# Every second expert weight unit loaded through ScalarE's DMA queue

## The diff under test

Of the units 12 to 71 of each layer (second quad up to the last pair) the odd ones are issued by ScalarE on its own DMA queue: those for the slots of w1 behind the Silu, those for the slots of w3 before the wait for the turned tokens, and those for the slots of w2 behind the copy. SyncE leaves them out. ScalarE's first six quads are written out instead of looped, since each unit has its own slot. Waits, sizes and bytes of the loads stay as they were.

```diff
+def on_act(i):
+    return QUAD_UNITS <= i < PAIR_UNITS * LAST_PAIR and i % 2 == 1
...
                 if i == EXPERT_SLOTS:
                     lead_loads()
+                if on_act(i):
+                    continue
                 sp.wait_ge(m.ring_used, g0 + i - EXPERT_SLOTS + 1)
...
         with sp.Fori(1, LAST_PAIR) as d:
-            for i in range(PAIR_UNITS):
+            for i in range(0, PAIR_UNITS, 2):
                 sp.wait_ge(m.ring_used, g0 + i - EXPERT_SLOTS + 1 + PAIR_UNITS * d)
                 expert_load(i, 2 * d + i // QUAD_UNITS, i % QUAD_UNITS)
...
-    def quad_of_experts(l, path, n, first=False):
+    def unit_loads(l, lo):
+        for i in range(lo, lo + 4):
+            if on_act(i):
+                quad, u = divmod(i, QUAD_UNITS)
+                slot = expert_slot(l, i)
+                act.wait_ge(m.ring_used, released(l, i - EXPERT_SLOTS))
+                act.dma_start(unit_tile(m.slots[slot], u), expert_unit(m, a, l, quad, u)).then_inc(
+                    m.ring_full[slot], 16)
+
+    def quad_of_experts(l, path, n, first=False, quad=None):
...
         fn(m.silu[:, :], bank[0][:, :], ACT.Silu).then_inc(e["silu_done"], 1)
+        if quad is not None:
+            unit_loads(l, QUAD_UNITS * quad + EXPERT_SLOTS)
         if first:
             copy_row(l, 2)
             copy_row(l, 3)
+        if quad is not None:
+            unit_loads(l, QUAD_UNITS * quad + EXPERT_SLOTS + 4)
         act.wait_ge(e["turned"], n + 1)
         act.copy(m.back[:, :, :], ...).then_inc(e["turned_copied"], 1)
+        if quad is not None:
+            unit_loads(l, QUAD_UNITS * quad + EXPERT_SLOTS + 8)
 
     def experts(l):
-        quad_of_experts(l, "first", QUADS * l, True)
-        with act.Fori(1, 2 * LAST_PAIR) as quad:
-            quad_of_experts(l, "first", quad + QUADS * l)
+        for quad in range(2 * LAST_PAIR):
+            quad_of_experts(l, "first", quad + QUADS * l, quad == 0, quad)
```

## The computation

```python
for l in range(DEPTH):
    ...
    h = rms_norm(x, norm1_g[l]) * (1.0 + scale1) + shift1
    mix = diff_fox_mixer(h, ...) if l % 2 == 0 else stick_breaking_mixer(h, ...)
    x = x + gate1 * mix
    h = rms_norm(x, norm2_g[l]) * (1.0 + scale2) + shift2
    x = x + gate2 * hier_moe(h, moe_w_gr[l], ..., moe_w1[l], moe_w3[l], moe_w2[l])

def hier_moe(h, w_gr, b_gr, w_er, b_er, w1, w3, w2):
    ...   # one group of four, the best two of its eight experts, and their gates
    for g in range(N_GROUPS):
        hid = (jax.nn.silu(jnp.einsum('nd,edf->nef', hf, w1[g]))
               * jnp.einsum('nd,edf->nef', hf, w3[g]))
        y = y + jnp.einsum('nef,efd->nd', hid * gate[:, g, :, None], w2[g])
```

## Baseline

| | before |
|---|---|
| median of 3 runs | 1237.12 us |
| span of the profiled execution | 1235.5 us |
| TensorE busy (matmul) | 907.1 us, 73% |
| ScalarE busy | 171.2 us, 14% |
| HBM read | 488.25 MB, 396 GB/s over the span |
| packets of SyncE's queue (q1) | 96.0% of 16 engines' span |
| packets of ScalarE's queue (q10) | 0.3% |
| chain that ended last | DMA 50%, PE 41%, DVE 5%, SPq 2% |

### One profiled run, no edit

The page is one execution under the profiler, slowest core; times in us unless marked ns, Lnnn a source line. Parts: engine busy times, 40 slices in busy tenths (PEclk is TensorE's granted clock), DMA queues, the critical chain, the costliest instruction groups (busy, mean ns, idle before and its releaser), DMA issues.

```text
span 1235.5 us, 13418 instructions
## 1 busy us (share of the span) xinstructions
PE 907.1 (73%) x5517; PEld 417.4 (34%) x5517; DVE 325.2 (26%) x644; ACT 171.2 (14%) x398; POOL 14.8 (1%) x81
## 2 busy tenths in 40 slices
PE   7999999656656556565889999966657565565578
PEld 3444445222222222122448664622222121222133
DVE  1578784101010101010127678501101010101011
ACT  2223413000000000000021455210000000000001
POOL 4000000000000000000000000000000000000000
PEclk9999999878787787878899999988778787877889
DMA  9998789999999999999999947899999999999998
GB/s 357 357 399 294 307 337 420 427 426 430 426 430 426 430 427 429 427 429 414 422 397 405 367 189 286 361 402 426 429 427 428 429 426 430 428 429 426 429 424 314
DMA packets 75670, 490.09 MB, mean 397 GB/s; under 512 B 18124, under 2 KB 18260, under 8 KB 48736
## 3 DMA queue, kind: packets, MB, share of 16 engines
q1 hardware_dynamic: 75312, 488.25, 96.0%
q10 hardware_dynamic: 304, 1.07, 0.3%
HBM read 488.25 MB, written 1.05 MB: 396 GB/s over the span
## 4 chain that ended last, share of the span: by engine, by line
DMA 50%; PE 41%; DVE 5%; SPq 2%; issue 1%; ACT 1%; DVEq 0%; ACTq 0%
DMA tokens<-in_moe_w_dram 47%; PE bank L1184 13%; PE bank L848 5%; PE bank L1257 4%; PE bank L903 4%; PE bank L1060 4%; DMA ring<-in_mod_w_dram 3%; SPq L522 2%; PE bank L1166 2%; DVE alone L1899 1%; PE bank L1209 1%; PE bank L756 1%; PE bank L987 1%; PE bank L971 1%; PE bank L1016 1%
## 5 line engine op out<-in xcount | busy, mean ns | idle before, releaser
L1184 PE MATMUL bank<-ring,region 128*32 128x512 f32 x1456 | 272.7, 691 | 154.8 <-DMA tokens<-in_moe_w_dram 85.5
L1257 PE MATMUL bank<-ring,region 128*32 128x512 f32 x704 | 127.1, 733 | 124.3 <-DMA ring<-in_moe_w_dram 72.9
L1184 PEld LDWEIGHTS bank<-ring,region 128*32 128x32 f32 x1456 | 67.4, 123 | 324.7 <-issue 278.7
L1184 PE MATMUL bank<-work,region 128*32 128x512 f32 x256 | 137.7, 693 | 0.0
L1184 PE MATMUL bank<-tokens,region 128*32 128x512 f32 x256 | 137.6, 693 | 0.0
L2353 DVE TENSOR_TENSOR region<-region,bank 128x512 f32<-128x512 f32 x16 | 11.0, 688 | 445.3 <-PE bank L1184 445.3
L848 PE MATMUL bank<-ring,tokens 128*128 128x512 f32 x256 | 114.3, 596 | 0.1
L1257 PEld LDWEIGHTS bank<-ring,region 128*32 128x32 f32 x704 | 33.6, 132 | 207.0 <-issue 188.1
L1477 ACT ACTIVATE region<-bank,shift,scale 128x128 f32<-128x128 f32 x64 | 24.1, 456 | 490.4 <-PE bank L1166 490.4
L2366 DVE TENSOR_TENSOR region<-bank,region 128x512 f32<-128x512 f32 (+1 forms) x34 | 22.4, 660 | 248.8 <-PE bank L1257 233.6
L1166 PEld LDWEIGHTS bank<-region,h 128*128 128x128 f32 x512 | 69.7, 216 | 44.6 <-issue 44.6
(11 more groups left out here) (308 smaller groups left out, 921.8 us busy)
## 6 DMA issues: line engine op xcount, KB each, us to landing
ring<-in_moe_w_dram SPq DMA_DIRECT2D x130, 2048.0 KB, 18.9
work<-in_moe_w_dram SPq DMA_DIRECT2D x22, 2048.0 KB, 23.9
tokens<-in_moe_w_dram SPq DMA_DIRECT2D x22, 2048.0 KB, 28.3
ring<-in_mod_w_dram SPq DMA_DIRECT2D x20, 2048.0 KB, 13.3
ring<-in_moe_w_dram SPq DMA_DIRECT2D x8, 1536.0 KB, 14.2
ring<-in_moe_w_dram SPq DMA_DIRECT2D x10, 1024.0 KB, 14.1
ring<-in_od_w_in_dram SPq DMA_DIRECT2D x5, 2048.0 KB, 19.2
ring<-in_mod_w_dram SPq DMA_DIRECT2D x8, 1024.0 KB, 14.4
```

Of the source, the lines that this page charges most:

```text
L1184: last = pe.matmul(bank[which][32 * j:32 * j + 32, :], m.seated[:, k, 32 * j:32 * j + 32], weights(4 * which + j, k * FE), start=(k == 0), ...
L1257: last = pe.matmul(bank[half][32 * j:32 * j + 32, :], m.hidT[:, c, 32 * j:32 * j + 32], weights(8 + j, c * D + half * COL), start=(c == 0) ...
```

## A guess before measuring

The prediction took the DMA to bound the expert stages. Its only counted term was a 4 us gain, a tenth of about 40 us, from filled dips in the rate, giving 1233 us, range 1215 to 1246.

## On the chip

The edit hardly moved the run time (+0.26%).

| | before | after |
|---|---|---|
| median of 22 runs each | 1237.91 us | 1240.78 us |
| lowest to highest | 1234.91 to 1243.58 us | 1238.04 to 1243.87 us |
| ratio after / before, 95% interval | | 1.0026 [1.0018, 1.0034] |
| span of the profiled execution | 1235.5 us | 1238.7 us |

A forecast was written before the change was run, and what follows sets the result against it.

The forecast's parts named there:

- What bounds the stage: Expert stages: the DMA bounds the time, one queue's packets filling 100.5% of the sixteen engines' time at 428 GB/s.
- SyncE's issue time: Expert loads: the 0.33 us per issue that SyncE saves lies behind a full queue and is worth nothing.
- ScalarE's lateness: Loads on ScalarE's queue: delay by one Silu and two row copies in a first quad, small against 10 us idle.
- the one queue never runs empty: Expert stages: about two units are still on their way when SyncE issues the next four loads.
- The rate: Expert loads: a second queue fills a tenth of the dips, 4 us of about 40 us gained.
- On the path only the rate can change: Expert groups: arrival order inside a group does not matter, since TensorE waits for all four units; no size of its own.
- strongest way to a longer time: Start of each layer: units 13 and 15 overtake 8 to 11, delaying a group up to 9.8 us; about 1247 us.
- The size of that way: Start of each layer: half of the 9.8 us delay is lost per layer, giving about 1247 us.

## Afterwards

### Why the prediction was wrong

**What bounds the stage** was right. The forecast said that the DMA bounds the expert stages and that neither SyncE's issue time nor ScalarE's lateness is worth anything. Between 300 and 560 us the rate was 428 GB/s with one queue and with two, and ScalarE's issues took 0.35 and 0.44 us (medians for the ring's tiles and for `tokens`) beside about 10 us of idle time per group. That the one queue never runs empty held but for one place: near 564 us, where the loads wait for TensorE, the kernel before loses 0.5 us.

**The rate** is the step that failed. The forecast read half-microseconds at 262 to 360 GB/s, between others at 459, as pauses of the one queue, of which a second queue would fill a tenth: 4 us of gain, the one term by which it differed from the time before. That term measured nothing. With two queues these dips nearly vanished from the view (lowest slice 360 GB/s) and the rate did not move: 427 GB/s over the same 20 us. There was no pause to fill. A packet of 16 KB takes 0.615 us and is counted in the slice of 0.5 us in which it starts; with its bytes spread over its own time, the one queue moves 427 to 430 GB/s in every slice. So 459 GB/s was never a rate that could be held: packet times that fill 100.5% of the engines at 428 GB/s already said that no idle time was there. The Trainium skill, "DMA: Bandwidth & Descriptors", section "Issuing engines are not separate DMA queues", says that loads started on several engines run on the same 16 DMA engines, and that only the sequencer's time to start them is saved. The trace agrees: 428 GB/s with one queue and with two.

**"On the path only the rate can change"** failed with it. The order changed too. On one queue a later load waited behind the earlier ones; on two, the later one shared the engines with them. The prediction had this as its strongest way to a longer time, but with nothing for it in its sum: units 13 and 15 take half the bandwidth while units 8 to 11 still wait. That is what came, and it is the main cause of the measured 2.9 us. The group of units 8 to 11 reached TensorE 9.3 us later in layer 0 and 8.0 us later in layer 1 (up to 9.8 us were named; 1.0 and 0.7 us of it these executions were apart ahead of the overtaking); the DMA then ran dry until TensorE gave that group's slots back, 1.35 us at 250 us and 1.3 us at 844 us. With those two units held back until unit 11 had landed, and all others still on ScalarE's queue, the kernel took 1238.51 us, 1.0005 [0.9994, 1.0016] of the kernel before. With those two units alone on ScalarE's queue it took 1240.26 us, 1.0021 [1.0008, 1.0033]. On the sharing, the same page of the Trainium skill, section "Queues, rings and completion order", says that each DMA engine goes round robin between the queues that have work. The trace agrees: 50.5% and 49.8% of the engines' time for the two queues from 340 to 360 us.

**The size of that way** was put too high: half of the 9.8 us lost per layer, 1247 us, which lies just outside the range that the forecast gave (to 1246). Only about 1.3 us of DMA time per layer were lost. By the trace, TensorE waits about 10 us for each group anyway, and a late group uses up that wait first: units 12 and 14 were still coming in while TensorE worked 9.1 us on the late group, and the engines stood idle only for the rest and the start of the next loads.

**Where the loss is given back.** In the two profiled executions layer 0's lag was 2.8 us at its sixth quad and 0.4 us at the first projection of layer 1 (647.07 and 647.46 us). A part came back through TensorE's clock. The chain at the last quad's w1 and w3 products, before and then after:

```profile
608.41 2.90 PE bank L1184 x16
...
613.50 12.28 PE bank L1184 x112
```

```profile
610.42 1.92 PE bank L1191 x16
...
613.88 12.28 PE bank L1191 x112
```

Before, TensorE had waited 3.1 us for the loads, the granted clock was at the lower of its two levels (0.50, which is 1.2 GHz) from 609.2 to 612.6 us, and the first 16 products took 2.90 us. After, it had waited 2.2 us, the clock stayed at the full level (1.00, 2.4 GHz), and they took 1.92 us. This is one execution of each, so it shows that a lag of layer 0 can be given back, not that it always is; at the end of layer 1, where both took 1.92 us, after was 2.5 us behind. What remains open is how much of the second queue's cost the holding of the two units leaves: held, they made the next group 5.3 us late in turn, and in its profiled execution, one of its two longest, that kernel lost 3.3 us near 566 us, where the loads wait for TensorE and the kernel before loses 0.5.

### What to carry to other kernels

Here one queue already kept the DMA engines full (100.5% of their time), and a second one added no bandwidth (428 GB/s with either) but took away the order: a later load on the empty queue slowed the earlier loads that the consumer was waiting for. Before splitting loads over two queues, look at what is still in the first one when the second gets its first load. Holding that load until the older ones have landed took most of the loss away here (1.0005 instead of 1.0026), though the held loads were then shared with in their turn; splitting from a point where nothing is queued was not tried. Dips in a finely cut rate are no proof of spare bandwidth: compare the slice with the time of one packet, and the mean over whole transfers with the packets' share of the engines.

### What the runs showed that was not expected

- The half-microsecond rates of one queue swing from 262 to 524 GB/s while the bytes flow at 427 to 430: a packet takes 0.615 us and is counted where it starts. With two queues the starts are spread more evenly (lowest slice 360 GB/s), at the same mean of 427.
- A delay of a group by 9.3 us cost only 1.35 us of DMA time, and with units 13, 15, 37, 39, 61 and 63 alone on ScalarE's queue, which makes three overtakings per layer and took 1242.30 us, the later ones cost less still (0.8 us at 368 us, none to be seen near 490 us).
- A lag of TensorE that costs no DMA time when it arises can cost it later. With the two units held, the bytes were 0.7 us later than in the kernel before at 560 us and TensorE 3.8 us late at the end of its group; behind the hole that follows the bytes were 3.2 us late.
